# Top-k block selection of a sparse attention split over two later turns, with its comparison matrices in the masks' place

### What is the reference?

```python
D_MODEL, SEQ, NSA_HEADS, NSA_KV_HEADS, NSA_DH, SEL_LEN, SEL_TOPK = 1024, 1024, 8, 2, 64, 64, 8

    n_sel = s // SEL_LEN
    top_k = min(SEL_TOPK, n_sel)
...
    imp = jnp.einsum('bghsn,jn->bgsj', p_cmp, jnp.asarray(overlap))
    blk = jnp.arange(n_sel)[None, :]
    cur = (pos // SEL_LEN)[:, None]
    sel_valid = blk <= cur
    forced = (blk == 0) | (blk == cur) | (blk == cur - 1)
    score = jnp.where(sel_valid, imp + FORCE_BONUS * forced, MASK_NEG)
    _, sel_idx = lax.top_k(score, top_k)
...
    def query_block(qb):
...
        idx = lax.dynamic_slice_in_dim(sel_idx, q0, Q_BLOCK, axis=2)
        kg = ks[b_ix, g_ix, idx]
        vg = vs[b_ix, g_ix, idx]
        kpos = idx[..., None] * SEL_LEN + jnp.arange(SEL_LEN)
        smask = kpos <= tq[None, None, :, None, None]
        ss = jnp.einsum('bqghd,bgqkld->bghqkl', qt, kg).astype(f32)
        ss = jnp.where(smask[:, :, None], ss, MASK_NEG)
        ps = jax.nn.softmax(ss.reshape(b, g_, hg, Q_BLOCK, -1), axis=-1).reshape(ss.shape).astype(dt)
        o_s = jnp.einsum('bghqkl,bgqkld->bqghd', ps, vg)
```

### What was edited?

In turn 7 the two comparisons stay where they are, but write to two places inside `maskg` instead of the third `pT` buffer. The other five operations leave turn 8: the two that join the matrices go to turn 9, the three that make `msel` to turn 11, each behind that turn's copy of the stick-breaking weights. ScalarE no longer waits for the finished selection before it first writes the third `pT` buffer. GpSimd widens `msel` into `maskg` when the last of the five is done, as before.

```diff
-        cgt, ceq = at("cgt", 53, [NG, NSEL, NSEL]), at("ceq", 55, [NG, NSEL, NSEL])
+        cgt, ceq = at("cgt", 152.5, [NG, NSEL, NSEL]), at("ceq", 154.5, [NG, NSEL, NSEL])
...
             if h == N0 + 1:
                 dstep(tt(cgt[:], si, sj, ALU.is_gt))
                 dstep(tt(ceq[:], si, sj, ALU.is_equal))
-            if h == N0 + 2:
+            if h == N0 + 3:
                 dstep(tt(ceq[:], ceq[:], ncst("lower").rearrange("p (j i) -> p j i", i=NSEL).unsqueeze(1)
                          .to_broadcast(full), ALU.mult))
                 dstep(tt(cgt[:], cgt[:], ceq[:], ALU.add))
+            if h == N0 + 5:
                 dstep(red(msel[:], cgt[:], AX_X, ALU.add))
                 dstep(nc.vector.tensor_scalar(msel[:], msel[:], float(TOPK), NEG, ALU.is_ge, ALU.mult))
                 tt(msel[:], msel[:], ncst("blkneg").unsqueeze(1).to_broadcast([P, NG, NSEL]), ALU.add).then_inc(mask_ok, 1)
...
                     UN.wait(act, u, "turned")
-                    if u == 2:
-                        act.wait_ge(mask_ok, 1)
                     if u >= 3:
                         UN.wait(act, (u - 3) // 2, "out")
...
                     SB.done("added", nc.vector.tensor_tensor(z, z, cs[:, 0:T], ALU.add))
-                if h != 4:
+                if h not in (4, N0 + 3, N0 + 5):
                     dve_cmp(dve, h)
...
                     SB.done("copied", nc.vector.tensor_copy(spT[v % 2][:].rearrange("p k n -> p (k n)"), pair(2)))
+                if h in (N0 + 3, N0 + 5):
+                    dve_cmp(dve, h)
```

### Where does the old version spend its time?

The page is one execution under the profiler, slowest core; times in us unless marked ns, Lnnn a source line. Parts: engine busy times, 40 slices in busy tenths (PEclk is TensorE's granted clock), DMA queues, the critical chain, the costliest instruction groups (busy, mean ns, idle before and its releaser), DMA issues.

```text
span 710.3 us, 9727 instructions; the slowest of 8 cores (704.1 to 710.3 us)
## 1 busy us (share of the span) xinstructions
PE 655.0 (92%) x3939; PEld 509.9 (72%) x3939; DVE 419.9 (59%) x585; ACT 297.4 (42%) x396; POOL 169.7 (24%) x202
## 2 busy tenths in 40 slices
PE   8899999999999679999999989879999877999996
PEld 6786668887888557878777746546666756878884
DVE  4715406356976813424342367996784497798894
ACT  5512134135441011121211266647744754677772
POOL 2322222246334322223230006270540030000000
PEclk9999999999999979999998999989999999999999
DMA  7826400001224151112207584621263597799980
GB/s 248 267 72 217 139 30 33 31 30 52 78 42 156 43 140 60 59 61 60 90 1 230 222 235 128 212 73 64 90 209 118 177 334 298 238 324 344 337 317 30
DMA packets 31086, 104.58 MB, mean 147 GB/s; under 512 B 11409, under 2 KB 12865, under 8 KB 24898
## 3 DMA queue, kind: packets, MB, share of 16 engines
q1 hardware_dynamic: 29728, 103.74, 44.8%
q10 hardware_dynamic: 1314, 0.23, 0.2%
HBM read 95.44 MB, written 8.52 MB: 146 GB/s over the span
## 4 chain that ended last, share of the span: by engine, by line
PE 69%; DVE 18%; ACT 5%; DMA 3%; issue 2%; ACTq 1%; SPq 1%; DVEq 0%
PE PS L756 14%; PE PS L257 14%; PE PS L1893 12%; PE PS L858 5%; PE PS L1238 4%; PE PS L489 3%; DVE late_lo L1879 3%; DVE R L1053 2%; DVE outer L1051 2%; PE PS L1581 2%; PE PS L1588 1%; PE PS L863 1%; PE PS L1604 1%; DMA gate_raw<-in_w_own 1%; PE PS L399 1%
## 5 line engine op out<-in xcount | busy, mean ns | idle before, releaser
L756 PE MATMUL PS<-hT_hi,w_hi 128*128 128x512 f32 (+1 forms) x224 | 89.8, 401 | 10.5 <-ACT staging L769 10.5
L235 POOL CAST w_hi<-w_raw 128x256 fp32r<-128x256 f32 (+1 forms) x74 | 38.1, 554 | 256.4 <-PE PS L756 139.0
L1879 DVE TENSOR_TENSOR late_lo<-ring,late_hi 128x2048 fp32r<-128x2048 f32 x40 | 93.2, 2341 | 8.4 <-ACT late_hi L1875 8.2
L756 PE MATMUL PS<-hT_lo,w_hi 128*128 128x512 f32 (+1 forms) x224 | 89.6, 400 | 0.0
L756 PE MATMUL PS<-hT_hi,w_lo 128*128 128x512 f32 (+1 forms) x224 | 89.1, 398 | 0.0
L1875 ACT ACTIVATE late_hi<-ring 128x2048 fp32r<-128x2048 f32 x40 | 76.0, 1913 | 17.9 <-PE PS L1893 10.1
L240 POOL TENSOR_TENSOR w_lo<-w_raw,w_hi 128x256 fp32r<-128x256 f32 (+1 forms) x74 | 77.7, 1077 | 1.9
L769 ACT ACTIVATE staging<-PS 128x512 f32<-128x512 f32 (+1 forms) x28 | 16.0, 575 | 120.5 <-PE PS L756 94.2
L257 PE MATMUL PS<-hT_hi,w_hi 128*128 128x512 f32 x144 | 58.3, 405 | 2.5 <-DVE hT_lo L314 2.5
L257 PE MATMUL PS<-hT_hi,w_lo 128*128 128x512 f32 x144 | 56.9, 395 | 0.0
L257 PE MATMUL PS<-hT_lo,w_hi 128*128 128x512 f32 x144 | 56.7, 394 | 0.0
(11 more groups left out here) (347 smaller groups left out, 1332.4 us busy)
## 6 DMA issues: line engine op xcount, KB each, us to landing
ring<-in_w_own SPq DMA_DIRECT2D x42, 1024.0 KB, 9.5
gate_raw<-in_w_own SPq DMA_DIRECT2D x24, 512.0 KB, 4.9
w_raw<-in_w_ctx SPq DMA_DIRECT2D x23, 512.0 KB, 4.2
own_raw<-in_w_own SPq DMA_DIRECT2D x4, 2048.0 KB, 12.0
staged<-staging SPq DMA_DIRECT2D x12, 512.0 KB, 5.2
xin<-in_x SPq DMA_DIRECT2D x8, 512.0 KB, 7.0
svraw<-staged SPq DMA_DIRECT2D x1, 2048.0 KB, 14.6
skT<-staged SPq DMA_DIRECT2D x2, 1024.0 KB, 7.8
```

Source lines behind the costliest of these rows:

```text
L235: cast = nc.gpsimd.tensor_copy(w_hi[b][:, ks], w_raw[b][:, ks])
L756: last = nc.tensor.matmul(PS[:, 6 + half, s.start - 512 * half:512], w[b][:, k, :], r[:, k, s], start=(n == 0), stop=(n == PER_JOB - 1))
L1879: nc.vector.tensor_tensor(late_lo[i % NSPLIT][:], ring[i % NRAW][:], late_hi[i % NSPLIT][:].bitcast(F32), ALU.subtract).then_inc(late_low, 1)
```

### How long did it take before?

| | |
|---|---|
| time, median of 3 runs | 715.85 us (711.47 to 720.23) |
| profiled execution, its own time | 712.12 us |
| profiled execution, span of the slowest core | 710.3 us |
| spans of the cores | 704.1 to 710.3 us |
| mean granted TensorE clock of the cores | 0.965 to 0.973 |
| PE, DVE, ACT, POOL busy (slowest core) | 655.0, 419.9, 297.4, 169.7 us |
| the chain that ended last | PE 69%, DVE 18%, ACT 5%, DMA 3%, issue 2% |

### What happened to the run time?

The changed kernel takes 710.69 us (median, 707.97 to 744.95) beside 713.9 us (711.28 to 786.05) for the kernel before in the same session.

What follows compares the result with a forecast made beforehand. TensorE sets the attention's pace, except where VectorE's chain delays unit 3's masking. Gains of 2.3, 1.6 and about 0.5 us make 4.4; about 1 lost leaves 3.3: 715.85 to 712.5 us, 708 to 717 in 8 of 10 cases.

Steps and rivals of the forecast that it cites:

- the dropped wait: ScalarE's wait before the third transposed copy: it ended before it mattered, so dropping it gives nothing.
- the chain from 499 us on: After the attention's gain: from 499 us the chain is TensorE's, so the 3.3 us left reach the end.
- The idle time term: Ahead of unit 4's scores: TensorE's 2.28 us idle goes, as unit 3's masking starts near 466; 2.3 us gained at once.
- The clock term: Behind the removed idle time: 1.6 us from the gate matmuls, about 0.5 from scores, if the clock stays up.
- The loss on the way to turn 14: Following both engines to turn 14: about 1 us of the 4.4 us gain is lost, 3.3 us are left.
- VectorE's slack: VectorE's own line gains only about 1 us, but it waits 3.58 us for turn 11's copy, so has slack.
- The strongest way to the other side: The two parts delay masking of units 4 and 6; TensorE idles, drops its clock twice, some 2 us net loss: 718 us.

### Why was the prediction right, with one term too large and one wait not named?

**Direction and size.** Forecast were 3.3 us less, 715.85 to 712.5 us, most likely within 1%; measured were 3.0 us less (ratio 0.9958, 0.9942 to 0.9973) and 710.69 us. The absolute median lies lower mainly because the kernel before itself measured 713.9 us beside it.

**Main cause.** Before, five selection operations of VectorE (5.2 us on the profiled core) stood in turn 8 ahead of the masking of unit 3, and TensorE could not write unit 4's scores until that masking was done: it stood idle 1.3 to 2.5 us on the eight cores, 1.86 on the mean, and then worked at the lower clock. The change puts them behind that masking, and the idle time is gone on every core: the distance between the scores of units 3 and 4 fell from 8.76 to 6.62 us, that between 4 and 5 from 9.05 to 7.78; 0.55 us were lost again by unit 8. That is 2.8 us in the stage, and all of it reaches the late stage (105.78 to 102.98 us from unit 2's scores). With only the matrices' place and ScalarE's wait changed and the five operations left in turn 8, the way from unit 2's to unit 11's scores stayed at 61.3 us (61.2 before, 58.4 after) and the idle time too. So it is the operations' place in VectorE's order, as said, and the dropped wait gives nothing, as said. The prediction let the gain reach the end because the chain from 499 us on would be TensorE's. That is too simple: in the late stage the chain runs through VectorE, ScalarE and transfers of weights too, and single cores need 147 to 152 us for it. But its mean over the cores is the same (149.6 and 149.3 us), so the gain does arrive.

**The idle time term** (2.3 us forecast from the profiled core) was right for that core and a little high for the mean of the cores (1.86). What was paid was only the part of VectorE's delay that reached beyond the transposes which TensorE has to do first, and which wait 2.44 us for a copy of ScalarE in any case. With two of the operations put back ahead of the masking, about 2 us of work, the way from unit 3's to unit 11's scores was 51.3 us, as with the change: nothing clear of the scatter was lost.

**The clock term** was too large: 2.1 us for the gate matmuls and the scores at full clock, "if the clock stays up". It stayed up on three of eight cores, and 1.27 us were won between units 4 and 5. The prediction took one idle time away and did not count the one before it: the 2.44 us wait for ScalarE's copy remains, and behind it five cores are still at the 1.2 GHz level for a while (granted 0.57 from 469 to 473 us on the slowest). With idle matmuls that fill 2.17 us of this wait all eight cores keep the clock and units 4 and 5 lie 6.91 us apart. The Trainium skill, page "TensorE: Matmul & The Clock Gate", section "What's actually happening", has the clock at 1.2 GHz when idle and 2.4 GHz when busy, by recent activity; the runs agree, as with this wait filled the clock stayed up on eight cores of eight, and with it empty on three. But the way then is 58.1 us against 58.4: what the clock gives, 1.0 us between units 3 and 5, is mostly taken by VectorE in turn 11, where TensorE waits 0.4 to 1.5 us for the sum of the first two units.

**The loss on the way to turn 14** was booked as 1 us without naming its places; 0.55 us were lost between units 5 and 8. About half of that is that same wait in turn 11, which the change has too, 0.24 to 0.80 us on four of the eight cores. The other 0.25 us stand between units 7 and 8 on every core (5.28 against 5.03): GpSimd widens the masks in turn 12 now, beside VectorE's operations of that turn (on the slowest core the diagonal took 1.15 us beside it), VectorE masks unit 7 later, and TensorE starts unit 8's scores 0.06 us behind that masking, where before it had 2.04 us to spare. In the two orders with all five operations in turn 9, where the widening falls into turn 10 or 11, the distance is 5.04 us, near the old one; with two operations back in turn 8 and three in turn 11 it is 5.29.

**So the closeness of the total is partly luck.** The clock term was 0.8 us too large, and so was the loss, by 0.45 us, which made up for half of it; 3.3 us were forecast, 2.8 measured in the stage and 3.0 (1.9 to 4.1) in the time. The mechanism of the first term, the idle time, is what the runs confirm.

**VectorE's slack.** The prediction said that VectorE has slack for the moved work, and argued from its 3.58 us wait in turn 11. That is true of the change, but the slack of turn 10 is thin, and this it did not say. With all five operations together in turn 9 the first idle time vanished just the same, but TensorE then stood idle 1.2 to 3.0 us in turn 11 ahead of the stick-breaking output product, and the way from unit 3's to unit 11's scores was 53.2 us (54.1 before, 51.3 with the change): 0.9 us won instead of 2.8. The split is thus not decoration; the last three operations must miss turn 10. They cost twice there: 1.1 us themselves, and they release GpSimd's widening of the masks, beside which VectorE's next operations took 1.15 instead of 0.35 us (the diagonal), 1.67 instead of 1.21 (softplus) and 2.43 instead of 2.29 (scan). With the five operations together and the widening held back until turn 11 that way was 51.9 us. So 1.3 of the 1.9 us that the one-piece order loses to the split come from the widening's moment; the other 0.6 fit the operations themselves, which no run separates further.

**A saving that was not forecast.** The durations of the five operations add up to 4.5 us on the mean of the cores before (3.8 to 5.2) and to 2.8 after (2.4 to 3.5). The prediction carried 2.7 and 2.4 us over to the two new places, from the core with 5.2; on the slowest core after they were 0.84 + 0.69 and 0.68 + 0.18 + 0.19. Before, GpSimd was preparing the selected keys beside them; in turn 9 it is mostly done. The four operations behind the multiply, before, core 4 (VectorE), and one of GpSimd's beside them:

```profile
466.99 0.98 DVE L1555 TENSOR_TENSOR cgt<-cgt,ceq 128x512 f32<-128x512 f32 x1
468.01 0.69 DVE L1556 TENSOR_REDUCE msel<-cgt 128x32 f32<-128x512 f32 x1
468.73 1.12 DVE L1557 TENSOR_SCALAR msel<-msel 128x32 f32<-128x32 f32 x1
469.88 0.63 DVE L1558 TENSOR_TENSOR msel<-msel,consts 128x32 f32<-128x32 f32 x1
```

```profile
468.53 1.27 POOL L1463 TENSOR_TENSOR kslc<-kslc_in,khigh 64x512 fp32r<-64x512 f32 x1
```

The cores after differ by how far GpSimd has got. On core 4 its last operation on the keys starts with the multiply, which takes 1.73 us; on core 1 it has just ended, and the multiply takes 0.68. Core 4, then core 1, GpSimd's and VectorE's line of each:

```profile
469.61 1.27 POOL L1463 TENSOR_TENSOR kslc<-kslc_in,khigh 64x512 fp32r<-64x512 f32 x1
469.70 1.73 DVE L1553 TENSOR_TENSOR ceq<-ceq,consts 128x512 f32<-128x512 f32 x1
```

```profile
461.93 1.28 POOL L1463 TENSOR_TENSOR kslc<-kslc_in,khigh 64x512 fp32r<-64x512 f32 x1
463.26 0.68 DVE L1553 TENSOR_TENSOR ceq<-ceq,consts 128x512 f32<-128x512 f32 x1
```

In the page "SBUF — State Buffer" of the Trainium skill, section "Who interferes with whom", a VectorE instruction with two SBUF inputs contends with GpSimd's reads, and a `tensor_reduce` never does on this chip. The trace agrees: the reduction took 0.67 to 0.69 us on every core before and after, the multiply 1.09 to 1.77 before and 0.68 to 1.73 after, the small add of the block bias 0.63 on the slowest core before and 0.19 after. How much of the 2.8 us this saving gives is not shown. Unit 5's scores did not need it, since the masking ahead of them had 2.4 us or more to spare on each core; in turn 11, where four cores wait for VectorE, it may count.

**The strongest way to the other side**, new idle times ahead of the units behind the two parts, did not come: in the changed kernel no core shows more than 0.8 us of idle time on TensorE in turns 10 to 12. A new idle time did come for the order in one piece, in another place than the one named, and even that order was not slower than the kernel before (ratio 0.9973, 0.995 to 0.9995).

**What stays open.** The times alone cannot tell the variants of the stage from each other: their ratios lie between 0.993 and 1.000 with intervals of up to 0.9 percentage points. The verdicts on parts of the gain rest on the distances within the traces, one execution of each variant, and differences of 0.2 to 0.3 us between them are within what one or two cores at the other clock level make. Whether two operations in turn 8 are better than the change is open: the time says 0.9929 (0.9884 to 0.9975), and the marks from unit 3 on are the same. Why the clock stays up on three cores behind the 2.44 us wait and not on the other five was not found.

### What carries over to other kernels?

Where two engines run through turns in program order, side work on one of them costs only what reaches beyond the other's next unavoidable wait; so before moving it, write down for each candidate turn when the other engine needs the next result, and check the turn after as well, since a block that fits behind one deadline may miss the next. Look also at what the finished side work sets off: a GpSimd job released in a tight turn can cost VectorE more than the operations that released it, and even in the better turn chosen here it costs 0.25 us. And count a clock gain only if no other idle time stands close by; here one did, and six tenths of the hoped-for gain came.

### What did the runs show of the hardware?

- The same 128x512 multiply on VectorE took 0.68 to 1.77 us, and a 128x32 `tensor_scalar` 0.18 to 1.12 us, the long ones beside GpSimd's copies and subtractions; a `tensor_reduce` over the same data stayed at 0.67 to 0.69 us in all traces.
- Also the scan, whose inputs both lie in SBUF, was longer beside GpSimd's work: 2.29 us alone, 2.43 beside the end of the mask widening, 2.58 and on single cores 3.24 beside the preparation of the keys.
- One float32 matmul of 128 x 128 x 128 stands as two instructions in the trace, 0.23 us together at full clock (40 instructions in 4.63 us).
- Behind a wait of 2.44 us on TensorE five of eight cores were at the lower clock; with 2.17 us of it filled by idle matmuls, none.
